# A two-layer trunk: the first modulation columns and the first tile's eviction moved ahead of later norms, tiles turned two ahead, one slab asked for in two requests

### What is the reference?

```python
shift, scale, gate = jnp.split(jax.nn.silu(c) @ mod_w[li] + mod_b[li], 3, axis=-1)
shift_c, scale_c, gate_c = jnp.split(jax.nn.silu(c_ctx) @ mod_w[li] + mod_b[li], 3, axis=-1)
hx = rms_norm(x, norm_w[li]) * (1.0 + scale[:, None]) + shift[:, None]
hc = rms_norm(ctx, norm_w[li]) * (1.0 + scale_c) + shift_c
...
q, k, v, ga, z, xbc, dt = jnp.split(h @ w_in, split_at, axis=-1)     # layer 0, for hx and hc
...
q, k, v, g = jnp.split(h @ w_in, 4, axis=-1)                         # layer 1, for hx and hc
...
x = x + gate[:, None] * out_x
```

### Which lines change?

Three things change. In layer 0, `modcol` and `trt` of tile 0 stand ahead of the `norm` of tile 1, and in the steady part of the list `kvdt` of tile t stands ahead of `trt` of tile t+1, `trp` of tile t+2 and `norm` of tile t+3. The fourth `mod` slab comes in two requests of four of its eight row blocks, and TensorE waits for the second only ahead of the fifth block. In layer 1, `k1` of tile 5 moves behind the eight `trn` stages.

```diff
     st += [("mod", 0, 2), ("modpick", 1)] + [("norm", 0, 0), ("modpick", 2)]
-    st += [("trp", 0)] + [("mod", 0, 3), ("norm", 0, 1)]
-    st += [("modpick", 3), ("modcol", 0), ("trp", 1), ("trt", 0)] + [("trt", 1)]
-    for t in range(2, NT + 2):
-        if t < NT:
-            st += [("norm", 0, t)]
-        if 3 <= t <= NT:
-            st += [("trp", t - 1), ("trt", t - 1)]
-        st += [("kvdt", t - 2)]
-        if t == 3:
+    st += [("trp", 0)] + [("mod", 0, 3)] + [("modpick", 3), ("modcol", 0), ("trt", 0)]
+    st += [("norm", 0, 1), ("norm", 0, 2)] + [("kvdt", 0), ("trp", 1), ("trt", 1), ("trp", 2), ("norm", 0, 3)]
+    for t in range(1, NT):
+        st += [("kvdt", t)]
+        if t + 1 < NT:
+            st += [("trt", t + 1)]
+        if t + 2 < NT:
+            st += [("trp", t + 2)]
+        if t + 3 < NT:
+            st += [("norm", 0, t + 3)]
+        if t == 2:
             st += [("params", 1)]
...
-    st = [("k1", 0, 4), ("norm", 1, NX - 1), ("k1", 0, 5)]
-    st += [("trn", 1, k, 0) for k in range(KD)] + [("rope", "k1", 0, 4), ("rope", "k1", 0, 5)]
+    st = [("k1", 0, 4), ("norm", 1, NX - 1)]
+    st += [("trn", 1, k, 0) for k in range(KD)] + [("k1", 0, 5), ("rope", "k1", 0, 4), ("rope", "k1", 0, 5)]
...
+                elif key == ("mod", 0, 3):
+                    for half in range(2):
+                        part = slice(4 * half, 4 * half + 4)
+                        sp.dma_start(dst[:, part, :], slab_source(key)[:, part, :]
+                                     ).then_inc((last_mod_in, arrived)[half], 16)
...
-                    (w,) = slabs(stage)
+                    if a == (0, 3):
+                        pe.wait_ge(last_mod_in, 16)
+                        w = slab_ap(stage)
+                    else:
+                        (w,) = slabs(stage)
                     bank = begin(stage)
                     for k in range(KD):
+                        if a == (0, 3) and k == 4:
+                            slabs(stage)
```

More of the change, by code:

```diff
@@ L616, in build @@
         lam_ready, lam_exp = sem("lam_ready"), sem("lam_exp")
-        w_scaled = sem("w_scaled")
+        w_scaled, last_mod_in = sem("w_scaled"), sem("last_mod_in")
         dve_chain, act_chain, pool_chain = sem("dve_chain"), sem("act_chain"), sem("pool_chain")
```

### Where does the old version spend its time?

How to read it: one execution, slowest core, us unless ns; L and a number is a source line. 1 busy time by engine, 2 the same in 40 slices (tenths; PEclk the granted TensorE clock), 3 DMA queues, 4 the chain that set the end, 5 groups by cost and what they waited for, 6 DMA issues and landing times.

```text
span 1130.2 us, 11905 instructions
## 1 busy us (share of the span) xinstructions
PE 1103.3 (98%) x4267; PEld 592.0 (52%) x4267; DVE 587.4 (52%) x1227; ACT 360.3 (32%) x834; POOL 176.6 (16%) x168
## 2 busy tenths in 40 slices
PE   5999999999999999999999999999999999999998
PEld 2665555655554444555544444444555555556654
DVE  0356667596737466776501225501456554458673
ACT  1522212244422344454300121101334334334450
POOL 0201000287623200000000004300012210000000
PEclk9899999999999999999999999999999999999999
DMA  9912340486751110010012040212022030200002
GB/s 354 341 14 82 136 149 1 156 266 212 238 197 78 56 46 11 1 56 1 1 32 98 0 163 11 85 54 74 1 75 75 1 112 1 75 1 1 1 1 75
DMA packets 47345, 94.16 MB, mean 83 GB/s; under 512 B 2886, under 2 KB 4711, under 8 KB 47287
## 3 DMA queue, kind: packets, MB, share of 16 engines
q1 hardware_dynamic: 43701, 84.56, 21.6%
q10 hardware_dynamic: 3330, 8.67, 2.0%
q0 software_dynamic: 256, 0.18, 0.4%
HBM read 91.17 MB, written 2.23 MB: 83 GB/s over the span
## 4 chain that ended last, share of the span: by engine, by line
PE 91%; DVE 3%; DMA 2%; ACT 1%; issue 1%; POOL 1%; ACTq 0%; DVEq 0%; POOLq 0%
PE ps L783 47%; PE ps L1046 11%; PE ps L974 6%; PE ps L1084 4%; PE ps L1106 4%; PE ps L946 3%; PE ps L825 2%; PE ps L1096 2%; PE ps L993 2%; PE ps L958 2%; PE ps L1025 2%; PE ps L1015 2%; PE ps L800 2%; PE ps L878 1%; DMA ring<-in_mod_w_dram 1%
## 5 line engine op out<-in xcount | busy, mean ns | idle before, releaser
L783 PE MATMUL ps<-ring,hT 128*128 128x512 f32 x736 | 321.2, 593 | 2.6 <-ACT y_all L1837 1.2
L783 PEld LDWEIGHTS ps<-ring,hT 128*128 128x128 f32 x736 | 137.6, 190 | 166.3 <-issue 165.1
L783 PE MATMUL ps<-hT,ring 128*128 128x512 f32 (+1 forms) x512 | 170.7, 487 | 1.2 <-ACT pool_mem L1681 0.7
L1882 POOL TENSOR_SCALAR stat<-stat 128x8 f32<-128x8 f32 (+3 forms) x52 | 20.1, 386 | 740.3 <-DVE stat L1435 237.7
L783 PEld LDWEIGHTS ps<-hT,ring 128*128 128x128 f32 x512 | 95.4, 190 | 69.0 <-issue 63.2
L974 PE MATMUL ps<-ring,hT 128*128 128x512 f32 x192 | 88.4, 594 | 0.0
L1046 PE MATMUL ps<-ring,hT 128*128 128x512 f32 x192 | 85.8, 592 | 0.0
L1883 POOL TENSOR_TENSOR stat<-stat 128x8 f32<-128x8 f32 (+3 forms) x52 | 66.9, 1287 | 4.3
L1467 DVE TENSOR_REDUCE stat<-ps 128x1 f32<-128x768 f32 x64 | 60.9, 952 | 10.2 <-PE ps L1084 10.0
L1253 DVE SCALAR_TENSOR_TENSOR pool_mem<-ps,halftap,pool_mem 128x254 f32<-128x254 f32 (+3 forms) x96 | 59.1, 616 | 3.4
L1846 ACT ACTIVATE xs_all<-ps,stat 128x768 f32<-128x768 f32 x64 | 57.3, 903 | 4.0 <-DVE stat L1468 3.5
(11 more groups left out here) (203 smaller groups left out, 1460.6 us busy)
## 6 DMA issues: line engine op xcount, KB each, us to landing
ring<-in_mod_w_dram SPq DMA_DIRECT2D x10, 2048.0 KB, 8.4
ring<-in_od_w_in_dram SPq DMA_DIRECT2D x8, 2048.0 KB, 7.9
ring<-in_ev_w_in_dram SPq DMA_DIRECT2D x7, 2048.0 KB, 9.3
pool_mem<-la_rows_dram SPq DMA_DIRECT2D x24, 512.0 KB, 7.0
ring<-in_ev_w_out_dram SPq DMA_DIRECT2D x4, 1536.0 KB, 6.5
ring<-in_od_w_out_dram SPq DMA_DIRECT2D x2, 2048.0 KB, 7.9
ring<-in_mod_w_dram ACTq DMA_DIRECT2D x1, 2048.0 KB, 9.4
xs_all<-in_x_dram SPq DMA_DIRECT2D x4, 512.0 KB, 12.9
```

The source lines that it names most:

```text
L783: mm = pe.matmul(bank[:, 0:width], lhs_of(k), rhs_of(k), start=(k == 0), stop=(k == count - 1))
```

### How long did it take before?

| what | us |
|---|---|
| time, median of 2 runs (range) | 1132.44 (1131.62 to 1133.25) |
| the profiled execution: its time / its span | 1132.1 / 1130.2 |
| TensorE busy in the span | 1103.3 (98%) |
| granted clock of TensorE, 20 to 25 / 25 to 30 / 30 to 35 / 35 to 40 / 40 to 45 us | 1.00 / 0.66 / 0.76 / 0.56 / 1.00 |
| the fourth `mod` stage on TensorE, in the chain | 27.43, for 2.79 |
| gains ready (VectorE, L1208) | 33.71 + 0.17 |
| `kvdt` of tile 0 / of tile 1, in the chain | 5.97 / 3.88 |
| TensorE free after `kvdt` of tile 5 | 64.56 |
| first `k1` stages (tiles 4 and 5), in the chain | 657.91, for 13.73 |

### What was expected?

TensorE, 98% busy, was taken to bound the kernel, so its idle or lower-clock time is lost. The terms 0.3 + 6.3 + 4.0 - 1.0 + 3 gave +12.6 us, so 1145 us, range 1138 to 1153.

### Did it help?

The kernel now needs 1.2% more time.

The changed kernel takes 1145.46 us (median of 7 runs, 1143.79 to 1145.87) against 1131.74 us for the kernel before (6 runs on the same chip, 1131.49 to 1133.25). The ratio is 1.0116, with a 95% interval of 1.0104 to 1.0129: 1.2% slower. The profiled execution took 1145.46 us, with a span of 1143.6 us, 13.4 us more than the span of before.

What follows compares the result with a forecast made beforehand.

Steps and rivals of the forecast that it cites:

- ScalarE's order in the steady loop: Layer 0, steady part: ScalarE copies each tile's `kvdt` out before evicting the next tile, so TensorE waits; +6.3 us.
- Layer 1's idle: Layer 1: the second `k1` no longer fills the wait for the last norm, +4.0 us, but hides an eviction wait, -1.0.
- Layer 1's clock: Layer 1, after the long idle: TensorE at the lower clock for some 6 us; +3 us.
- The beginning: Layer 0's start: gains come 1.5 us earlier, but TensorE waits for tile 0's eviction until about 33.9; +0.3 us.
- the clock will be as low as before: Layer 0's first `kvdt`: assumed at the same low clock, where it took 6.04 us against 3.88 later.
- The split request: Fourth `mod` slab, layer 0's start: it was there before TensorE was free; 0 us.
- The two ways out: Whole kernel: the strongest ways to miss the forecast, down to 1131 us or up to 1155 us; no chance given each.
- The way to 1131 us: Whole kernel: clock stays full as gaps and earlier columns shift its fall, and ScalarE's evictions overlap more; 1131 us.
- the clock fall in the short gaps of the loop: Layer 0's steady part: a lower clock after each gap, some 2 us a tile; 1155 us.

### Why was the prediction right?

The forecast was 1145 us, 1.1% slower; 1145.46 us was measured, 1.2% slower.

**The main cause.** The new list orders ScalarE's work in two places so that TensorE waits for it. In layer 0 ScalarE now copies a tile's projection out before it evicts the next turned tile. In layer 1 it evicts the first projection before it squares for the last norm, as before, but the second projection no longer fills that wait. With the eviction put ahead of the copies in layer 0's loop and layer 1's order put back, the kernel took 1132.82 us against 1132.98 us for the kernel before: the whole loss is gone. Alone, the first gave back 7.5 us (1137.96) and the second 5.6 us (1139.83), from 1145.46.

**ScalarE's order in the steady loop, forecast +6.3.** Right. The forecast had TensorE idle for 1.2 us ahead of the projections of tiles 2 to 4, 2.1 ahead of tile 5's and 0.6 ahead of tile 1's. The trace shows 1.19, 1.12, 1.19, 2.07 and 0.83, together 6.40. Two small terms were missing. Behind each wait 16 recorded matmuls take 4.12 us in the chain of waits instead of 3.88, which is 1.2 us over five tiles. Against that, the wait of 0.69 us ahead of the next projection was gone, and with it another 0.24. That makes 6.67, and the two profiles differ there by 6.66. The swap that lets ScalarE evict first, and changes nothing in TensorE's order, made this stretch 6.5 us shorter, which settles the cause: not the turning two ahead. Tile 1's wait stayed at 0.83 us with the swap; it comes from tile 1 being turned right ahead of its projection.

**Layer 1's idle, forecast +4.0, less 1.0.** Right. TensorE idled for 4.07 us, because ScalarE had to wait for the end of the first projection before it squared. The norm itself takes under 3 us: with its stage ahead of the first projection in the list it was done 2.5 us before TensorE needed it, and the kernel took 1137.69 us, 7.8 us less than the changed one. With layer 1's old order put back instead it took 1139.83 us; so with the norm in time, the second projection behind the transposes is worth 2.1 us by the medians, whose intervals overlap, and 1.3 by the spans of the two profiles. The eviction wait that it hides is 0.98 us, as forecast.

**Layer 1's clock, forecast +3.** Right in kind and nearly in size. The granted clock was at 0.50 (1.2 GHz) from within the idle stretch until 682 us, and the 32 transposes took 6.23 us; at 1.00 (2.4 GHz) they take 3.6 to 3.8. With multiplications whose result nobody reads in the same wait the clock stayed at 1.00, they took 3.71 us, 2.5 us less, and the kernel took 1142.37 us, 3.1 us less. The layer's sum was 5.74 us by the profile, 6.0 by the forecast.

**The beginning, forecast +0.3.** This is the one term that did not hold. The forecast had TensorE start tile 0's projection at about 33.9, where before it had started to turn tile 1 at 33.63, and the clock as low as before. (It set the 6.04 us of that projection in the timeline beside 3.88 us of a later one in the chain of waits; in the chain it is 5.97.) In the changed kernel's own profile, 1.17 us were lost: the first projection ended at 41.87 with tile 1 still to turn (0.87), against 41.57 before with tile 1 turned. The +0.30 between those two ends looks like the forecast but leaves the turning out. Five more kernels with the same instructions up to there were profiled. In four of them that projection started at 33.52 to 33.91, as forecast, and ended at 40.15 to 40.63; with the turning behind it, that is between 0.6 us gained and about even. In the fifth it ended at 42.46. The four are each the fastest execution of their kernel and the fifth the slowest of its own, so what a middle execution of the changed beginning loses or gains is not shown.

The step that was too simple is "the clock will be as low as before": these executions of the same instructions were not granted the same clock in the first 40 us. In 20 to 25 us it was 0.68 in the changed kernel's own profile, where the third modulation stage took 3.52 us instead of 1.96, and 0.59 in the profile that ended at 42.46; the four that ended early had 1.00 there. The gains were ready at 33.63 in the first and at 31.88 to 32.26 in those four, 1.6 to 2.0 us earlier than before, near the 1.5 of the forecast. The early columns gain little even so, because TensorE had used their wait to turn tile 1 (1.97 us at the lower clock), and it now does that later (0.87 us at the full clock) and waits 0.83 us for its eviction.

The Trainium skill, "TensorE: Matmul & The Clock Gate", Part 1, says that the warm-up varies from run to run, as the chip's activity window runs free of the kernel's start. The ends at 40.15, 41.87 and 42.46 us for the same instructions agree with it, though no run here shows the window itself.

**The split request.** The forecast gave the fourth modulation slab, asked for in two parts, no effect. In both traces the fourth modulation stage starts as soon as TensorE has turned tile 0 (at 27.43 before, at 29.04 after, with no wait between them), so its slab was not what TensorE waited for. The request in two parts was not tried alone, so that it costs nothing elsewhere is not shown.

**The two ways out.** The way to 1131 us, with the clock full and ScalarE's evictions overlapping more than forecast, did not come. Nor did the clock fall in the short gaps of the loop, which would have led to 1155: idles of 1.1 to 2.1 us between stretches of 4 to 5 us of matmuls left it at 1.00.

### What carries over to other kernels?

When one list orders all engines, moving a stage moves it on each of them: walk the new list once for every engine, and look at which piece of work stands just ahead of the one that the busiest engine waits for. What an engine can do only after the matmuls end (a copy out) belongs behind what it can do under them (the next tile's eviction). Work that fills a wait is worth the wait and also the clock that the wait would cost (here 4.07 and 2.5 us), so before it is moved away the wait has to be removed, here by one swap of two stages.

### What did the runs show of the hardware that was not expected?

- Transposes alone brought the clock back. TensorE had done nothing else since 672.76 us; the granted clock was 0.50 from 676 to 682 us, with transposes from 676.82, and 0.99 in 682 to 683 us. When they began at full clock they stayed at it, 3.76 us for 32. The Trainium skill, "TensorE: Matmul & The Clock Gate", Part 4 (PE-mode transpose), says that the full rate doesn't engage for transpose mode; for these float32 transposes, which the profile records as matmuls, the measurement shows otherwise.
- The same work ended up to 2.3 us apart between executions (40.15 to 42.46), with the granted clock in 20 to 25 us at 1.00 where it ended early and at 0.68 and 0.59 where it ended late. With both orders mended, ten executions spread over 4.75 us (1129.12 to 1133.87). A change worth 1 us can't be judged by one execution of such a kernel.
- After an idle of 0.8 to 2.1 us, a group of 16 matmuls takes 4.12 us in the chain, where it takes 3.88 right behind other work, at the same clock of 1.00: each gap cost 0.24 us beyond its own length. The ends of matmuls are modelled in the profile, so this is not settled as a duration of the chip.
